# Retention scores and values in three split products, and modulation sums by rows

## What was changed

Scores and weighted values of all four heads are formed from high and low parts in three products. ScalarE writes the high parts of queries and keys, of the masked scores and of the values; VectorE writes the low ones. The sum of a modulation chunk over the partitions is made in another way: VectorE transposes it in blocks of 32 x 32 and adds up 32 neighbours, and TensorE ends it with four matmuls of at most 8 columns against a matrix of four stacked 32 x 32 identities. Of the 20 chunks 8 instead of 12 are early ones; the early weighings are four in each head, no longer six, and the late ones four in each step of the hidden layer. The places at which TensorE takes up a finished chunk move accordingly.

```diff
-EARLY = 12
+EARLY = 8
+EXTRA_AT = (2, 3, 5, 7, 9, 11, 13, 15, 17, 19, 21)
...
+        def turned_sums(c):
+
+            return (at(3072, 1024) if c < EARLY else at(6144, 1024)), st[:, 32 + 32 * (c % 2):64 + 32 * (c % 2)]
...
# ScalarE, per head
+                act.wait_ge(sem["roped"], h + 1)
+                if h == RH - 1:
+                    act.wait_ge(sem["ada_used"], 2 * EARLY)
+                act.activation(QK_HI[h], QKT, ACT.Copy).then_inc(sem["head_high"], 1)
                 ahead(f"va{h}")
+                act.wait_ge(sem["sc_read"], h + 1)
+                if h == RH - 1:
+                    act.wait_ge(sem["ada_used"], 2 * EARLY)
+                act.activation(PT_HI[h], PT, ACT.Copy).then_inc(sem["head_high"], 1)
                 used(f"vb{h}")
-                act.activation(VN[:, :, :], ps[:, a:a + 4, :], ACT.Copy).then_inc(sem["v_read"], 1)
+                act.activation(VN_HI, ps[:, a:a + 4, :], ACT.Copy).then_inc(sem["head_high"], 1)
                 ahead(f"vb{h}")
...
# VectorE
+            dve.tensor_reduce(every[:, :], ident.rearrange("p (q n) -> p n q", q=4), AX.X, ALU.add)
...
-                m = mod[:, d, 4 * n:4 * n + 4, 0:r]
-                dve.tensor_reduce(m.rearrange("p j m -> p m j"), ps[:, b:b + r, :].rearrange("p m (j n) -> p m j n", j=4), AX.X, ALU.add)
-                drain()
-                op(m, m, bias, ALU.add).then_inc(sem["mod_ready"], 1)
+                sums = bank(b)[:, 0:4 * r].rearrange("p (m j) -> p j m", m=r)
+                op(mod[:, d, 4 * n:4 * n + 4, 0:r], sums, bias, ALU.add).then_inc(sem["mod_ready"], 1)
+
+            def row_sums(c):
+
+                r = len(rows_of(c))
+                turned, sums = turned_sums(c)
+                drain()
+                dve.transpose(turned[:, 0:512 * r], acc_of(c)[0][:, 0:r, :].rearrange("p m n -> p (m n)"))
+                drain()
+                dve.tensor_reduce(sums[:, 0:16 * r], turned[:, 0:512 * r].rearrange("p (g n) -> p g n", n=32), AX.X, ALU.add).then_inc(sem["row_sums"], 1)
+                drain()
 
             def weigh(n=1):
...
+                    if ks[-1] == KD - 1:
+                        row_sums(c)
...
+            def value_low(h):
+                drain()
+                dve.wait_ge(sem["head_high"], 3 * h + 3)
+                lo(VN_LO[h], ps[:, head_banks(h)[0]:head_banks(h)[0] + 4, :], VN_HI).then_inc(sem["head_low"], 1)
...
+                if h:
+                    value_low(h - 1)
                 weigh()
                 ahead(f"qa{h}")
                 weigh()
...
                 if h:
                     on_lo(h - 1)
-                else:
-                    weigh()
-                    ahead("g00")
-                    mod_sums(b + 2)
-                    weigh()
...
-                if h:
-                    mod_sums(b)
-                    ahead(f"g0{h}")
-                    weigh()
-                    mod_sums(b + 2)
-                    weigh()
-                    ahead(f"g1{h}")
-                    mod_sums(b)
-                else:
-                    mod_sums(b)
-                    ahead("g10")
+                ahead(f"g0{h}")
+                weigh()
+                mod_sums(b + 2)
+                weigh()
+                ahead(f"g1{h}")
+                dve.wait_ge(sem["head_high"], 3 * h + 1)
+                lo(QK_LO, QKT, QK_HI[h]).then_inc(sem["head_low"], 1)
+                mod_sums(b)
                 ahead(f"va{h}")
                 dve.wait_ge(sem["sc_full"], h + 1)
                 sc = ps[:, b:b + 3, :].rearrange("p b (h n) -> p (b h) n", h=2)
                 for t, g in enumerate((G1[:, 128:384], G1[:, 0:256], G2[:, 128:384], G2[:, 0:256], G1[:, 128:384], G1[:, 0:256])):
                     i = stt(out=PT[:, t, :], in0=sc[:, t, :], scalar=RDK ** -0.5, in1=g, op0=ALU.mult, op1=ALU.mult)
                 i.then_inc(sem["sc_read"], 1)
-                weigh()
                 ahead(f"vb{h}")
-                weigh()
+                dve.wait_ge(sem["head_high"], 3 * h + 2)
+                lo(PT_LO, PT, PT_HI[h])
 
             def add_strip(b, c0, signal):
 
...
# VectorE, hidden layer: i in 0..13 and 15..21
-                weigh(2 if i % 3 == 2 else 3)
+                weigh(4)
...
# TensorE
             def extra(b):

                 c = s.next("extra") - 1
-                acc, done = acc_of(c)
-                pe.wait_ge(sem["ada_used"], done)
-                for m in rows_of(c):
-                    for j in range(4):
-                        i = turn(bank(b + m)[:, j * P:(j + 1) * P], acc[:, m, j * P:(j + 1) * P])
+                n = 4 * len(rows_of(c))
+                pe.wait_ge(sem["row_sums"], c + 1)
+                for q in range(4):
+                    i = pe.matmul(ps[32 * q:32 * q + 32, b, 0:n], every[:, :], turned_sums(c)[1][:, 0:4 * n].rearrange("p (g q) -> p g q", q=4)[:, :, q], start=True, stop=True)
...
 
             def values(h):
                 a = head_banks(h)[0]
-                pe.wait_ge(sem["v_read"], h + 1)
-                pe.wait_ge(sem["sc_read"], h + 1)
+                pe.wait_ge(sem["head_low"], 2 * h + 2)
                 for t in range(4):
                     keys = [(0, 0), (1, 1), (2, 2), (3, 3)] if t < 2 else [(4, 2), (5, 3)]
                     for n, (m, j) in enumerate(keys):
-                        i = pe.matmul(bank(a + t), PT[:, m, (t % 2) * P:(t % 2 + 1) * P], VN[:, j, :], start=(n == 0), stop=(n == len(keys) - 1))
+                        c = slice((t % 2) * P, (t % 2 + 1) * P)
+                        pe.matmul(bank(a + t), PT_HI[h][:, m, c], VN_HI[:, j, :], start=(n == 0), stop=False)
+                        pe.matmul(bank(a + t), PT_LO[:, m, c], VN_HI[:, j, :], start=False, stop=False)
+                        i = pe.matmul(bank(a + t), PT_HI[h][:, m, c], VN_LO[h][:, j, :], start=False, stop=(n == len(keys) - 1))
                 i.then_inc(sem["rpv_full"], 1)
 
...
                 feature(g, f"g0{h}", 0, 0)
-                if h:
-                    pe.wait_ge(sem["ot_mul"], h)
-                    extra(b)
                 used(feature(g + 1, f"g0{h}", 1, 0))
                 pe.wait_ge(sem["qk_read"], h + 1)
                 feature(a + 2, f"g1{h}", 0, 0)
+                if h:
+                    pe.wait_ge(sem["ot_mul"], h)
                 extra(b + 2)
...
-                pe.wait_ge(sem["roped"], h + 1)
+                pe.wait_ge(sem["head_low"], 2 * h + 1)
                 mod_read()
                 sc = ps[:, b:b + 3, :].rearrange("p b (h n) -> p (b h) n", h=2)
                 for t, (j, q0) in enumerate(((0, 0), (1, 0), (2, 0), (3, 0), (2, 256), (3, 256))):
+                    k, q = slice(j * P, (j + 1) * P), slice(q0, q0 + 256)
                     for c in range(2):
-                        i = pe.matmul(sc[:, t, :], QKT[:, 2 + c, j * P:(j + 1) * P], QKT[:, c, q0:q0 + 256], start=(c == 0), stop=(c == 1))
+                        pe.matmul(sc[:, t, :], QK_HI[h][:, 2 + c, k], QK_HI[h][:, c, q], start=(c == 0), stop=False)
+                        pe.matmul(sc[:, t, :], QK_HI[h][:, 2 + c, k], QK_LO[:, c, q], start=False, stop=False)
+                        i = pe.matmul(sc[:, t, :], QK_LO[:, 2 + c, k], QK_HI[h][:, c, q], start=False, stop=(c == 1))
                 i.then_inc(sem["sc_full"], 1)
```

More of the change, by code:

```diff
@@ L222, in build @@
         st = sb("st", [P, 176])
+        every = sb("every", [P, 32])
         ps = ctx.enter_context(nc.psum_tensor("ps", [P, 8, 512], F32))
@@ L229, in build @@
                  "rstd_ready", "on_hi", "on_lo", "ident_in", "sz_set", "cols_full", "cols_read", "c_in",
-                 "xt_full", "xt_read", "xm_ready", "h_part", "front_used", "xc_in", "ada_used", "row_ready", "at_full",
-                 "mod_ready", "qk_half", "qk_read", "g_read", "sc_full", "sc_read", "v_read",
+                 "xt_full", "xt_read", "xm_ready", "h_part", "front_used", "xc_in", "ada_used", "row_ready", "at_full", "row_sums",
+                 "mod_ready", "qk_half", "qk_read", "g_read", "sc_full", "sc_read", "head_high", "head_low",
                  "rpv_full", "on_ready", "ot_full", "ot_mul", "xa_read", "x0_ready",
@@ L326, in build @@
         VN, GT = at(4096, 4, 512), at(6144, 4, 512)
+        PT_LO = sb("PT_LO", [P, 6, 256], F32R, arena_at)[:, :, :]
+        QK_LO = sb("QK_LO", [P, 4, 512], F32R, arena_at)[:, :, :]
+        QK_HI = [big_hi[:, 2048 * h:2048 * (h + 1)].rearrange("p (a b) -> p a b", a=4) for h in range(RH)]
+        VN_HI = sb("VN_HI", [P, 4, 512], F32R, arena_at + 4 * 4096)[:, :, :]
+        PT_HI = [big_hi[:, 2048 * h:2048 * h + 1536].rearrange("p (a b) -> p a b", a=6) for h in range(RH)]
+        VN_LO = [big_lo[:, 2048 * h:2048 * (h + 1)].rearrange("p (a b) -> p a b", a=4) for h in range(RH)]
         G1, G2, T1, T2 = (at(8192 + 384 * n, 384) for n in range(4))
@@ L568, in _ @@
             for c in range(EARLY):
-                if c in (5, 11):
+                if c == 4:
                     for m in range(2):
```

(48 more changed lines are left out.)

## The computation

```python
def chunk_retention(q, k, v, log_gamma, s0):   # chunks of 128
    ...
    def step(s, qkv):
        qc, kc, vc = qkv
        att = jnp.einsum('bihd,bjhd->bhij', qc, kc) * d_intra
        o = jnp.einsum('bhij,bjhv->bihv', att, vc) + jnp.einsum('bihd,bhdv->bihv', qc, s) * d_cross
        s = s * d_chunk + jnp.einsum('bjhd,bjhv->bhdv', kc * d_state, vc)
        return s, o
...
def retention_mixer(h_ctx, h_lat, w_in, decay_logit, norm_g, w_out, need_ctx):
    ...                      # 4 heads, q and k 256 wide, v 512 wide
    qc, kc, vc, gc = proj(h_ctx)
    ql, kl, vl, gl = proj(h_lat)
    ql, kl = rope_2d(ql), rope_2d(kl)
    ...
    att = jnp.einsum('bihd,bjhd->bhij', qc.astype(f32), kcf) * d_bi
    o_ctx = jnp.einsum('bhij,bjhv->bihv', att, vcf)
    return retention_output(o_ctx, gc, norm_g, w_out), y_lat
...
def first_block(...):        # 256 latent and 256 context rows, width 1024
    s_lat = jax.nn.silu(c)[:, None, :]
    s_ctx = jax.nn.silu(c_ctx)[None, None, :]
    for i in range(DEPTH):   # 2: retention, then differential attention
        mod_l = jnp.split(s_lat @ ada_w[i] + ada_b[i], ADA_CHUNKS, axis=-1)   # 6 x 1024
        mod_c = jnp.split(s_ctx @ ada_w[i] + ada_b[i], ADA_CHUNKS, axis=-1)
        h_lat = modulate(x_lat, mod_l[0], mod_l[1])
        ...
        x_lat = x_lat + mod_l[2] * y_lat
        x_lat = x_lat + mod_l[5] * swiglu(modulate(x_lat, mod_l[3], mod_l[4]), ffn_w_in[i], ffn_w_out[i])
        ...
x = second_block(first_block(x, ...), ...)   # two more layers, not touched
```

## Where the time went without the edit

| | before |
|---|---|
| median of the timed runs | 2000.56 us |
| the profiled execution's own time | 2000.79 us |
| its span in the profile | 1999.0 us |
| PE busy | 1969.6 us (99%), 10289 matmuls |
| PEld busy | 1647.0 us (82%) |
| DVE busy | 1307.4 us (65%) |
| ACT busy | 845.2 us (42%) |
| granted TensorE clock | 0.998 |
| HBM read | 319.62 MB |

### Its profile

How to read it: one execution, slowest core, us unless ns; L and a number is a source line. 1 busy time by engine, 2 the same in 40 slices (tenths; PEclk the granted TensorE clock), 3 DMA queues, 4 the chain that set the end, 5 groups by cost and what they waited for, 6 DMA issues and landing times.

```text
span 1999.0 us, 25463 instructions
## 1 busy us (share of the span) xinstructions
PE 1969.6 (99%) x10289; PEld 1647.0 (82%) x10289; DVE 1307.4 (65%) x1561; ACT 845.2 (42%) x1006; POOL 75.7 (4%) x130
## 2 busy tenths in 40 slices
PE   8999999999999999999999999999999999999998
PEld 6878778788888888877778888898888888988886
DVE  4887978555554453677776655676865677687565
ACT  5332332124232222446665544564544446445442
POOL 0000000000111001000000000000000000000000
PEclk9999999999999999999999999999999999999999
DMA  9544444253644343332156655544665455546552
GB/s 357 198 135 147 147 152 157 93 178 92 205 143 158 111 136 125 116 106 85 64 145 193 195 186 183 173 166 148 229 197 194 159 191 170 174 168 217 195 188 75
DMA packets 251527, 322.36 MB, mean 161 GB/s; under 512 B 10369, under 2 KB 166322, under 8 KB 250642
## 3 DMA queue, kind: packets, MB, share of 16 engines
q1 hardware_dynamic: 235152, 262.77, 40.5%
q0 software_dynamic: 15184, 56.31, 8.3%
q10 hardware_dynamic: 1074, 1.66, 0.2%
HBM read 319.62 MB, written 1.07 MB: 160 GB/s over the span
## 4 chain that ended last, share of the span: by engine, by line
PE 88%; DVE 5%; ACT 2%; DVEq 2%; issue 1%; DMA 1%; ACTq 0%; SPq 0%
PE ps L2374 13%; PE ps L2375 13%; PE ps L2350 6%; PE ps L2922 6%; PE ps L3183 6%; PE ps L2388 5%; PE ps L2384 5%; PE ps L2385 5%; PE ps L2837 4%; PE ps L2298 3%; PE ps L3186 3%; PE ps L2453 2%; PE ps L2928 2%; PE ps L2932 2%; PE ps L2929 2%; PE ps L2840 2%
## 5 line engine op out<-in xcount | busy, mean ns | idle before, releaser
L1277 DVE TENSOR_TENSOR w_lo<-raw,w_hi 128x2048 fp32r<-128x2048 f32 (+1 forms) x236 | 534.6, 2270 | 211.0 <-ACT w_hi L644 210.5
L644 ACT ACTIVATE w_hi<-raw 128x2048 fp32r<-128x2048 f32 (+1 forms) x236 | 446.7, 1897 | 261.8 <-PE ps L2350 164.7
L2374 PE MATMUL ps<-w_hi,big_hi 128*128 128x512 f32 x760 | 298.2, 392 | 1.1 <-DVE big_lo L1762 0.9
L2375 PE MATMUL ps<-w_hi,big_lo 128*128 128x512 f32 x760 | 296.1, 390 | 0.0
L2384 PE MATMUL ps<-hT_hi,w_hi 128*128 128x512 f32 (+1 forms) x512 | 191.7, 379 | 1.0 <-issue 1.0
L2385 PE MATMUL ps<-hT_lo,w_hi 128*128 128x512 f32 (+1 forms) x512 | 190.2, 376 | 0.0
L2374 PEld LDWEIGHTS ps<-w_hi,big_hi 128*128 128x128 f32 x760 | 142.8, 188 | 30.3 <-DVE big_lo L1762 1.1
L2375 PEld LDWEIGHTS ps<-w_hi,big_lo 128*128 128x128 f32 x760 | 142.8, 188 | 28.8 <-issue 0.2
L3183 PE MATMUL ps<-h_both,w_hi 128*128 128x512 f32 x512 | 127.9, 392 | 0.0
L1399 DVE SCALAR_TENSOR_TENSOR raw<-front,const,raw 128x512 f32<-128x512 f32 x168 | 118.8, 748 | 7.0 <-issue 1.3
L2388 PE MATMUL ps<-hT_hi,w_lo 128*128 128x512 f32 (+1 forms) x512 | 119.8, 376 | 0.9 <-DVE w_lo L1277 0.9
(11 more groups left out here) (317 smaller groups left out, 3153.7 us busy)
## 6 DMA issues: line engine op xcount, KB each, us to landing
raw<-ffn_w_in SPq DMA_DIRECT2D x88, 512.0 KB, 5.1
raw<-w_in SPq DMA_DIRECT2D x80, 512.0 KB, 4.6
raw<-w_up SPq DMA_DIRECT2D x64, 512.0 KB, 4.7
raw<-w_down SPq DMA_DIRECT2D x64, 512.0 KB, 4.5
raw<-ret_w_in SPq DMA_DIRECT2D x48, 512.0 KB, 5.5
front<-ada_w POOLq DMA_DIRECT2D x24, 1024.0 KB, 5.5
raw<-ffn_w_out SPq DMA_DIRECT2D x40, 512.0 KB, 4.6
raw<-ada_w POOLq DMA_DIRECT2D x64, 256.0 KB, 4.1
```

The lines of the kernel that those rows point to most:

```text
L644: act.activation(SPLIT_HI[PAIR_OF[u]][:, 0:m], raw[:, RAW_OF[u], 0:m], ACT.Copy).then_inc(sem["hi_ready"], 1)
L1277: op(SPLIT_LO[PAIR_OF[u]][:, 0:m], raw[:, RAW_OF[u], 0:m], SPLIT_HI[PAIR_OF[u]][:, 0:m].bitcast(F32), ALU.subtract).then_inc(sem["lo_ready ...
L2374: pe.matmul(out, x[0][:, t * P:(t + 1) * P], w, start=start, stop=False)
L2375: pe.matmul(out, x[1][:, t * P:(t + 1) * P], w, start=False, stop=False)
```

## Forecast, written ahead of the run

TensorE was taken to bound the kernel, busy 1969.6 of 1999.0 us. About 17 us of savings on its queue, less 9 us of waits given back, led to a forecast of 1991 us, range 1980 to 2002.

## Timing with the edit

The edit cost 2.0% of the run time.

The changed kernel takes 2040.84 us (median of four runs, 2038.78 to 2045.98); the kernel before takes 2000.62 us beside it. The ratio is 1.0204, with a 95% interval of 1.0185 to 1.0223: 40 us slower, where 1991 us, 9.6 us faster, was forecast.

The account below looks back on a forecast made before the run.

Parts of the forecast that it names:

- two kinds of waits: First layer's heads: TensorE waits about 1 us at the values and about 2 us for normed tiles, each in three heads.
- VectorE has room in the hidden layer for the four chunks moved there: FFN stages: VectorE was said to have room for the four moved chunks; no time was put on it.
- A split product: Scores and values on TensorE: about 0.227 us for 512 columns and 0.12 us for 256.
- items of 9, 4, 2 and 3 us: TensorE savings: value products 9, score products 4, slow first products about 2, tiny matmuls replacing transposes 3 us.
- 9 given back: First layer's heads: waits at the values and for the normed tiles together give back 9 us of the savings.
- slow first ones: First product behind an fp32 group, 0.79 us, goes four times at values, milder at scores: about 2 us saved.
- the 41.8 and 21.4 us taken for the old ones: Old fp32 matmuls on TensorE: 48 value matmuls take 41.8 us in two passes each, 48 score matmuls 21.4 us.
- at the values (3 forecast): Low parts on VectorE end at 289.6 us, TensorE starts values at about 289: perhaps 1 us wait in three heads.
- at the normed tiles (6 forecast): Norm starts near where it was while TensorE wants the normed tiles sooner: about 2 us in three heads.
- The tiny matmuls: Modulation sums: 80 tiny fp32 matmuls at 12 to 15 us replace 128 transposes of at most 17.3 us; 3 us saved.

## Looking back

### Why the prediction was wrong

**The main cause.** The kernel is 40 us slower because in the hidden layer VectorE, no longer TensorE, sets the pace. Four pieces of the modulation matrix have to land and be weighed in each step, through two landing slots. In the chunks of two rows a step of VectorE takes 13.9 us on average, 3.3 us of it a wait for refills, against 10.9 us of TensorE. Four slots in place of two, with the same loads and the same arithmetic, brought the time from 2040.8 to 2011.7 us; four slots and the take-up of the chunks after steps 12 and 20 in place of 13 and 21 brought it to 1995.9 us, below the 2000.6 us of the kernel before. The take-up alone, with two slots, brought 2033.3 us. So of the 45 us between, 29 are the slots' alone, 7.5 the place's alone, and 8 come only when both are mended.

The trace gives the same sum from TensorE's side. From the first product of the hidden layer to the second layer's first score product the changed kernel takes 47.8 us longer than the kernel before (471.8 for 424.0 us), after a gain of 7.4 us ahead of it. In that stretch TensorE waits 35.8 us for VectorE's modulation values, row sums and gate products (24.3 and 6.2, 3.5, and 1.8 us), works for about 21 us at half clock behind four of these waits, which costs about 10 us, and takes up 12 chunks instead of 7, which costs 1.4 us. Together that is 47 of the 47.8 us.

**The step that failed.** The forecast of 1991 us was TensorE's savings less two kinds of waits in the first layer's heads. It said in one sentence that VectorE has room in the hidden layer for the four chunks moved there, and put no term for it into the sum. The trace of before had the warning. In the 170 us from 480 us on, VectorE waited 38.4 us for these loads and had 32.4 us of slack, waiting for ScalarE. The change raised the pieces per step from 2.67 to 4, brought the four chunks with two rows into this stage (1.46 us a piece, for 0.75 with one row) and added 1.4 to 2.5 us of row sums in every second step. VectorE's busy time looked like room:

```profile
480.00:650.00 170.00, 170.00 (x817) 143.18 (x816) 85.10 (x95) 47.44 (x48) 21.85 (x40) 1.00 0.52 158
```

(kernel before; after the 170 us these are the busy us of TensorE, its weight loads, VectorE, ScalarE and GpSimd, then granted clock, DMA share and GB/s). But VectorE's waits on loads were as good as work: with the changed kernel's four weighings split two and two around the other work of the step, the time stayed at 2042.3 us.

**How large it should have been.** The kernel before shows how fast a slot is refilled:

```profile
566.61 1.59 DVE L1399 SCALAR_TENSOR_TENSOR raw<-raw,const 128x512 f32<-128x512 f32 x2
572.19 0.75 DVE L1399 SCALAR_TENSOR_TENSOR raw<-raw,const 128x512 f32<-128x512 f32 x1 [3.98 <-DMA raw<-ada_w]
```

The first of the two weighings ends after about 0.8 us, and its slot is weighed again 4.8 us later. In the changed kernel, between 487 and 566 us, six such refills took 4.0 to 5.2 us, 4.7 us on average (1.46 us of the other slot's piece and 2.6 to 3.7 us of wait). With 1.46 us of weighing, 4.7 us of refill and two slots, a piece comes every 3.1 us and four of them take 12.4 us: above TensorE's 10.9 us before any row sum is formed. The steps of the changed kernel without row sums took 12.0 and 12.5 us. The same sum with the one-row pieces of before gives 2.67 pieces in about 7.4 us, which did fit. The Trainium skill, "DMA: Bandwidth & Descriptors", section "Anatomy of one DMA", puts a fixed cost of about 2.0 us on a transfer of this kind, issued by GpSimd, beside the time of its bytes, which for a quarter of a megabyte would come to 2.6 us as an estimate from that page. The trace of the changed kernel has a median of 3.3 us from issue to landing between 480 and 650 us, so the page's sum is a fifth too low here, and the measurement decides:

```profile
raw<-ada_w POOLq DMA_DIRECT2D x52, 256.0 KB, 3.3
```

**The row sums.** The forecast saw them only where heads change, not in the hidden layer. With the late chunks' row sums left out the kernel took 2028.3 us: they carry 12.5 us as long as two slots bound the step. With four slots they fit: a pair of VectorE's steps then takes 21.4 us, against 21.8 us of TensorE.

**A built-in wait.** The forecast did not look at where TensorE takes up the chunks. The kernel before did so after steps 12 and 19 and had a step in hand; the change does it after 13 and 21, right in front of the projection that needs the same PSUM banks (the memory that TensorE writes its sums to). Even with VectorE on time this costs two waits of 5.5 us, with 4.2 us of work at half clock behind each. Taking the chunks up one step earlier, with four slots, brought 15.9 us.

**The clock.** Each of the waits of 3.4 us and more from the first head on was followed by a stretch at 1.2 GHz, which no term of the forecast held. Windows of the changed kernel around the longest wait, TensorE alone (us, busy us and matmuls, granted clock, DMA share, GB/s):

```profile
632.00:637.00 5.00, 5.00 (x23) 1.00 0.40 134
637.00:647.00 10.00, 0.28 (x9) 0.65 0.62 186
651.00:657.00 6.00, 5.27 (x12) 0.50 0.80 263
657.00:662.00 5.00, 5.00 (x23) 0.98 0.47 24
```

TensorE stood for 14.4 us, the clock went to half, and for 5.3 us after TensorE went on (651.73 to 657.01) the products started 0.43 us apart, for 0.227 at 2.4 GHz: 12 products, where 23 fit into 5 us before and after. With four slots and the earlier take-up the clock stays at 2.4 GHz through the whole hidden layer.

**What held.** A split product costs what was forecast, 0.23 us for 512 columns and 0.12 us for 256. The sum for the first layer's heads came out near the measured gain (the forecast has about 17 us saved, from items of 9, 4, 2 and 3 us that add up to 18, and 9 given back; the hidden layer starts 7.4 us earlier, 461.1 for 468.5 us), but in part by luck, since its items were off both ways. The products with their slow first ones were to save 15 us (9, 4 and 2) and save 11.3 us by the starts, because the 41.8 and 21.4 us taken for the old ones are busy times that count overlap. Waits and slower turning take 7.7 us: 0.5 at the values (3 forecast), 4.5 of wait and 2.7 of slower turning at the normed tiles (6 forecast). A wait of 3.4 us for row sums in the first head was not forecast. The tiny matmuls were put at 12 to 15 us beside 17.3 us of transposes, again a busy time, 3 us saved. By the starts each chunk now delays TensorE's other work by 0.38 us, for 0.89 us (two rows) and 0.45 us (one row) with transposes: 7.6 us in place of about 14.3 us for the 20 chunks, 6.7 us saved.

**The last 1.5 us.** The kernel with four slots and the earlier take-up still needs 1.5 us more than the kernel before from the start of the hidden layer to the second layer's first score product (425.5 for 424.0 us). The change takes up 12 chunks there, the kernel before 7. One take-up in the kernel with four slots and the earlier take-up, and one in the kernel before:

```profile
498.88 0.25 PE L2363 MATMUL ps<-st,every 128*32 128x8 f32 x8
499.05 0.50 PE L2419 MATMUL ps<-hT_hi,w_hi 128*128 128x512 f32 x1
```

```profile
516.35 0.60 PE L2298 MATMUL ps<-const,raw 128*128 128x128 f32 x4
516.70 0.47 PE L2384 MATMUL ps<-hT_hi,w_hi 128*128 128x512 f32 x1
```

12 times 0.38 us less 7 times 0.45 us is 1.4 us.

**Left open.** No run puts the four moved chunks back among the early ones, so what they cost apart from the two-row pieces and the higher number of pieces per step is not shown.

### What to carry to other kernels

An engine that is off the path has room only if its waits can be filled: add up the step as work plus refill time of the buffers it reads, and set that beside the bottleneck's step, stage by stage. When more small loads are put through a fixed number of slots, work out what one slot can take in a step; here two slots could not take four pieces, and splitting the weighings two and two did not help. A hand-over between engines is safer a step in front of the place where its buffer is next needed: here that was worth 15.9 us once the slots were right.

### What the runs showed of the hardware that was not expected

- Four fp32 matmuls of 4 or 8 columns against 32 weight columns, eight entries in the trace, let the next product start 0.18 us later (498.88 to 499.05 us), 0.022 us an entry, although an entry's duration in the trace is 0.19 us.
- In the first head TensorE's granted clock is 0.98 in the wait of 3.4 us (window 87.5 to 90.7 us) and 0.50 in the 3.2 us of work behind it, where products start 0.43 us apart; after the wait of 14.4 us it was still at half 5 us into the work.
- VectorE's transpose of 128 x 1024 fp32 words in 32 x 32 blocks takes 1.25 us, and the sum of 32 neighbours over the same words 1.22 us; a product of two operands over half as many words takes 0.69 us. So neither costs more per word than that product.
